# Three passes with the sample tile on its own, in place of two passes

**Profile.** The page is one execution under the profiler, slowest core; times in us unless marked ns, Lnnn a source line. Parts: engine busy times, 40 slices in busy tenths (PEclk is TensorE's granted clock), DMA queues, the critical chain, the costliest instruction groups (busy, mean ns, idle before and its releaser), DMA issues.

```text
span 2727.0 us, 18630 instructions
## 1 busy us (share of the span) xinstructions
PE 1843.5 (68%) x4703; PEld 915.7 (34%) x4703; DVE 1475.6 (54%) x3224; ACT 431.6 (16%) x978; POOL 1592.4 (58%) x1618
## 2 busy tenths in 40 slices
PE   6879893499889689777555655555655555565555
PEld 3567572144345335433222222222222222222222
DVE  1532348856666455878985444444444444444444
ACT  1211110142244312111110000100000010000000
POOL 0000001766666466676777777777777777777775
PEclk9766696799999899887777777777777777777777
DMA  6731044889978599888889998889989899999997
GB/s 195 208 74 43 1 170 143 301 331 352 343 241 268 205 374 355 326 301 282 288 305 342 323 318 310 317 316 344 317 310 320 314 317 323 312 316 314 322 316 258
DMA packets 266631, 757.64 MB, mean 278 GB/s; under 512 B 66687, under 2 KB 75155, under 8 KB 266560
## 3 DMA queue, kind: packets, MB, share of 16 engines
q0 software_dynamic: 184320, 671.17, 69.8%
q1 hardware_dynamic: 82248, 85.71, 9.5%
HBM read 745.97 MB, written 11.04 MB: 278 GB/s over the span
## 4 chain that ended last, share of the span: by engine, by line
POOL 38%; issue 19%; PE 6%; DVE 4%; DMA 3%; POOLq 1%; ACT 1%; DVEq 0%; ACTq 0%
POOL u_rows L701 21%; POOL v_rows L701 14%; PE ps L986 4%; DMA u_rows<-in_peer_u_dram,idx_u 2%; POOL idx_u L697 2%; DVE u_rows L1560 2%; PE ps L966 1%; POOL idx_v L697 1%; DMA v_rows<-in_peer_v_dram,idx_v 1%; PE ps L887 1%; POOLq L696 0%; DVE q_or_top L1479 0%; DVE q_or_top L1486 0%; DVE mixT L1480 0%; PE ps L935 0%
## 5 line engine op out<-in xcount | busy, mean ns | idle before, releaser
L986 PE MATMUL ps<-v_rows,diag 128*128 128x512 f32 x1920 | 1130.1, 751 | 741.1 <-ACT diag L1246 565.2
L1560 DVE CUSTOM_DVE_ANT_0 u_rows<-u_rows,tok_rows 128x1024 f32<-128x1024 f32 x640 | 746.8, 1223 | 688.4 <-DMA u_rows<-in_peer_u_dram,idx_u 680.2
L701 POOL DMA_INDIRECT u_rows<-in_peer_u_dram,idx_u x640 | 787.2, 1230 | 289.5 <-issue 161.9
L986 PEld LDWEIGHTS ps<-v_rows,diag 128*128 128x128 f32 x1920 | 455.2, 246 | 1392.0 <-issue 676.3
L701 POOL DMA_INDIRECT v_rows<-in_peer_v_dram,idx_v x640 | 690.3, 1079 | 270.3 <-issue 146.4
L697 POOL COPY idx_u<-idx 128x4 uint32 (+1 forms) x160 | 71.7, 448 | 457.6 <-DVE gates L1548 456.6
L1239 ACT ACTIVATE gelu<-dots 128x4 f32<-128x4 f32 x160 | 32.8, 205 | 1546.9 <-DVE dots L1560 1546.9
L1578 DVE SCALAR_TENSOR_TENSOR tok_rows<-v_rows,coef,tok_rows 128x1024 f32<-128x1024 f32 x160 | 205.9, 1287 | 112.2 <-DMA v_rows<-in_peer_v_dram,idx_v 100.8
L1246 ACT ACTIVATE diag<-ident,coef 128x128 f32<-128x128 f32 x480 | 157.5, 391 | 238.8 <-DVE coef L1568 238.8
L767 PE MATMUL ps<-wbuf,hT 128*128 128x512 f32 x400 | 175.8, 595 | 2.6 <-issue 2.6
L966 PE MATMUL ps<-hT,wbuf 128*128 128x256 f32 (+1 forms) x512 | 149.7, 448 | 2.3 <-ACT hT L1218 2.3
(11 more groups left out here) (173 smaller groups left out, 1166.3 us busy)
## 6 DMA issues: line engine op xcount, KB each, us to landing
wbuf<-in_w_in_dram SPq DMA_DIRECT2D x10, 2048.0 KB, 9.8
wbuf<-in_peer_wq_dram SPq DMA_DIRECT2D x8, 2048.0 KB, 12.1
u_rows<-in_peer_u_dram,idx_u POOLq DMA_INDIRECT x640, 5.8
v_rows<-in_peer_v_dram,idx_v POOLq DMA_INDIRECT x640, 5.8
tok_rows<-in_cache_k_dram SPq DMA_DIRECT2D x64, 128.0 KB, 2.8
wbuf<-in_w_out_dram SPq DMA_DIRECT2D x4, 2048.0 KB, 10.6
v_rows<-in_cache_v_dram SPq DMA_DIRECT2D x32, 256.0 KB, 6.5
work<-in_x_prompt_dram SPq DMA_DIRECT2D x7, 512.0 KB, 9.5
```

Source lines behind the costliest of these rows:

```text
L701: nc.gpsimd.indirect_dma_start(rows[:, half, k, :], None, table[0], bass.IndirectOffsetOnAxis(ap=stage[:, half, k:k + 1], axis=0)).then_in ...
L986: ins = pe.matmul(y_ps[:, 512 * j:512 * j + 512], diag[:, half, k, :], v_rows[:, half, k, 512 * j:512 * j + 512], start=(opens and k == 0) ...
L1560: ins = v.tensor_tensor_reduce(u_rows[:, half, k, :], u_rows[:, half, k, :], tok_rows[:, t % 2, :], 1.0, 0.0, ALU.mult, ALU.add, dots[:, h ...
```

**Timings so far.**

| | before |
|---|---|
| time, median of 3 runs | 2721.12 us (2711.57 to 2724.53) |
| span of the profiled execution | 2727.0 us |
| busy: TensorE, DVE, GpSimd, ScalarE | 68%, 54%, 58%, 16% |
| DMA | 757.64 MB, 278 GB/s over the span |
| gathers (queue q0) | 671.17 MB, 69.8% of the span of 16 DMA engines |

**Task.**

```python
h = rmsnorm(x); q, k, v, a, gate = split(h @ w_in)            # 1024 -> 5 x 512
att  = stick_breaking_attention(rmsnorm(q), rmsnorm(k), v)     # 8 heads of 64, strictly causal
       # prompt: over its own 512 keys; sample: over 512 cached keys per stream and its own 16
c    = silu(layernorm(dwconv31(a * sigmoid(gate))))            # 31 taps, 512 channels
x    = x + concat(att, c) @ w_out
hh   = rmsnorm(x); qh = hh @ peer_wq                           # 1024 -> 2048, 8 heads x 2 halves
sv, si = top16(qh . peer_keys)                                 # 128 keys for each half
picks  = top16 over the 16 x 16 sums of each head              # 8 x 16 = 128 experts for each token
y    = x + sum over picks of softmax(top) * gelu(hh . peer_u[e]) * peer_v[e]
```

**Change tried.** The first pass is now the first prompt tile alone, the second the sample tile alone, the third the last three prompt tiles. Expert work starts in the second pass: 30 groups are spread through it by a table of costs, and 34 through the third; 96 stay behind it. The order of the tiles in the expert work is 1, 0, 2, 3, 4. The sample attention no longer uses the expert buffers: keys go through three slots in the unused part of kT, turned keys into the unused columns of hT and mixT, values into v_sb, q_or_top and work. Its unit is now four of the eight streams for a pair of heads (8 units, z of 640 columns) in place of all eight streams with the first prompt tile beside them (4 units, 1536 columns). The first prompt tile has units of its own, four heads each, 512 columns. Convolution of each tile runs in its own pass. The weights are loaded three times.

```diff
 
 
 NT = 1 + SEQ // P
-PASSES = [[0, 1], [2, 3, 4]]
+PASSES = [[1], [0], [2, 3, 4]]
+FIRST, SAMPLE, REST = 0, 1, 2
+ORDER = [u for tiles in PASSES for u in tiles]
 TMAX = max(len(t) for t in PASSES) * P
 GATE, CONVA, KEY, VAL, QRY = 4, 3, 1, 2, 0
...
 
 COST = {"norm": 4, "proj": 7, "att": 6, "attsum": 5, "ln": 14, "outhalf": 8, "out": 9, "query": 6.5,
         "pickstep": 4.5, "pick": 4.5}
+SAMPLE_COST = {"att": 14, "attsum": 8, "ln": 8, "query": 3.5}
+IN_SAMPLE_PASS = 30
+
+
+def cost(it):
+
+    if it[0] in SAMPLE_COST and it[1] == SAMPLE:
+        return SAMPLE_COST[it[0]]
+    return COST.get(it[0], 0)
 
 
 def att_units(p):
 
-    return HEADS // 2 if p == 0 else HEADS
+    return {FIRST: HEADS // 4, SAMPLE: HEADS, REST: HEADS}[p]
 
 
 def plan():
 
     items = [("setup",)]
-    peers = [(t, g) for t in (0, 1) for g in range(NGRP)]
+    peers = [(e, g) for e in (0, 1) for g in range(NGRP)]
+    starts = []
     for p, tiles in enumerate(PASSES):
         n0 = p * WPP
+        starts.append(len(items))
         if p == 0:
             items += [("wload", 0), ("wload", 1)]
         items += [("norm", p, u) for u in tiles] + [("fence", "norm", p)]
@@ -72,8 +85,9 @@
         body.append(("projend", p))
         body.append(("fence", "proj", p))
         for h in range(att_units(p)):
-            if p == 0:
-                body += [("kturn", h, b) for b in range(DEC_B)]
+            if p == SAMPLE:
+                c, half = divmod(h, 2)
+                body += [("kturn", c, b) for b in range(4 * half, 4 * half + 4)]
             body.append(("att", p, h))
             if h >= 1:
...
         items += [("ln", p), ("fence", "att", p)]
         items += [("outhalf", p, u) for u in tiles] + [("wload", n0 + 7)]
         items += [("out", p, u) for u in tiles] + [("wload", n0 + 8), ("outend", p), ("fence", "out", p)]
-        early = [("pickstep", p, u, 0, k) for u in (tiles[:1] if p == 0 else tiles)
-                 for k in range(PICK_STEPS)]
+        early = [("pickstep", p, u, 0, k) for u in tiles for k in range(PICK_STEPS)]
         for m in range(UNITS):
             items.append(("query", p, m))
 
...
+                if n < len(PASSES) * WPP:
                     items.append(("wload", n))
         items += [("queryend", p), ("fence", "query", p)]
         for u in tiles:
-            if p == 0 and u != tiles[0]:
-                items += [("pickstep", p, u, 0, k) for k in range(PICK_STEPS)]
             items += [("pickstep", p, u, 1, k) for k in range(PICK_STEPS - 1)]
             items.append(("pick", p, u))
-            if u <= 1:
...
+                items.append(("peerload", ORDER.index(u)))
         items.append(("fence", "pick", p))
-
-
-    start = items.index(("pickstep", 0, 1, 0, 0))
-    costs = [COST.get(it[0], 0) for it in items[start:]]
-    out, done, spent = items[:start], 0, 0
-    for it, cost in zip(items[start:], costs):
-        out.append(it)
-        spent += cost
-        want = int(len(peers) * spent / sum(costs) + 1e-6)
-        for n in range(done, want):
-            if n:
-                t, g = peers[n - 1]
-                if g == 0 and t:
-                    out.append(("ysum", t - 1))
-                out.append(("add", t, g))
-            out.append(("dots",) + peers[n])
-        done = want
+    starts.append(len(items))
+
+    out, done = items[:starts[SAMPLE]], 0
+    for a, b, upto in ((starts[SAMPLE], starts[REST], IN_SAMPLE_PASS), (starts[REST], starts[-1], len(peers))):
+        stretch, before, spent = items[a:b], done, 0
+        total = sum(cost(it) for it in stretch)
+        for it in stretch:
+            out.append(it)
+            spent += cost(it)
+            want = before + int((upto - before) * spent / total + 1e-6)
+            for n in range(done, want):
+                if n:
+                    t, g = peers[n - 1]
+                    if g == 0 and t:
+                        out.append(("ysum", t - 1))
+                    out.append(("add", t, g))
+                out.append(("dots",) + peers[n])
+            done = want
     assert done == len(peers)
     out += [("peerload", 2), ("add",) + peers[-1]]
...
-        kTc = uflat[:, 0:4096].rearrange("p (b r k) -> p b r k", b=DEC_B, r=KR)
-        convS = uflat[:, 4096:4096 + CC * DEC_B * 46].rearrange("p (c b w) -> p c b w", c=CC, b=DEC_B)
-        o = 4096 + CC * DEC_B * 46
-
-        q_pairs = uflat[:, o:o + 1024].rearrange("p (c b h t) -> p c b h t", c=CC, b=DEC_B, h=2)
-        hist_rows = uflat[:, o:o + 1024].rearrange("p (a c) -> p a c", a=2)
-        tap_rows = uflat[:, o + 1024:o + 1536]
...
+        hflat = hT_all[:, :]
+        mflat = mixT_all[:, :]
+
+        def by_pass(flat, p):
+
+            t = len(PASSES[p]) * P
+            return flat[:, 0:DC * t].rearrange("p (c t) -> p c t", c=DC)
+
+        q_pairs = q_or_top[:, 0:1024].rearrange("p (c b h t) -> p c b h t", c=CC, b=DEC_B, h=2)
+        hist_rows = v_sb[:, 2:4, :]
+        convS = convP[:, :, HIST + P:HIST + P + DEC_B * (HIST + DEC_T)].rearrange("p c (b w) -> p c b w", b=DEC_B)
+        KC_SLOTS = 3
+        kc = [kT[:, :, (2 + s) * P:(3 + s) * P] for s in range(KC_SLOTS)]
+        kTc = [f[:, DC * P + 512 * s:DC * P + 512 * (s + 1)] for f in (hflat, mflat) for s in range(DEC_B // 2)]
+        vc = [t.rearrange("p (h r d) -> p h r d", h=2, r=KR) for t in (
+            v_sb[:, 2, :], v_sb[:, 3, :], v_sb[:, 4, :], q_or_top[:, 1024:1536],
+            work[:, 640:1152], work[:, 1792:2304], work[:, 2944:3456], work[:, 3456:3968])]
 
         xs = work[:, 0:2 * D].rearrange("p (a d) -> p a d", a=2)
         h2s = work[:, 2 * D:4 * D].rearrange("p (a d) -> p a d", a=2)
...
                     else:
                         sp.dma_start(conv_prompt[0, 0], src[P - HIST:P, :]).then_inc(turn_out[n % 2], 16)
 
-            def load_cache(c, what):
-                for b in range(DEC_B):
-                    if what == "k":
-                        if c >= 1:
-                            sp.wait_ge(kturn_mm, DEC_B * (c - 1) + b + 1)
-                        for h in range(2):
-                            sp.dma_start(kc[:, b, :, h, :],
-                                         cache_k[0, b, 2 * c + h].rearrange("(p r) d -> p r d", r=KR)
-                                         ).then_inc(kc_in[b], 16)
-                    else:
-                        if c >= 2 and b == 0:
-                            sp.wait_ge(att_o, c - 1)
-                        sp.dma_start(vc[:, c % 2, b, :, :, :].rearrange("p h r d -> p h (r d)"),
-                                     cache_v[0, b, 2 * c:2 * c + 2].rearrange("h (p r) d -> p h (r d)", r=KR)
-                                     ).then_inc(vc_in[c % 2], 16)
+            def load_keys(n):
+
+                c, b = divmod(n, DEC_B)
+                if n >= KC_SLOTS:
+                    sp.wait_ge(kturn_mm, n - KC_SLOTS + 1)
+                for h in range(2):
+                    sp.dma_start(kc[n % KC_SLOTS][:, :, HD * h:HD * h + HD],
+                                 cache_k[0, b, 2 * c + h].rearrange("(p r) d -> p r d", r=KR)
+                                 ).then_inc(kc_in[n % KC_SLOTS], 16)
+
+            def load_values(c, half):
+
+                if c >= 1:
+                    sp.wait_ge(att_o, unit(SAMPLE, 2 * (c - 1) + half))
+                for b in range(4 * half, 4 * half + 4):
+                    sp.dma_start(vc[b].rearrange("p h r d -> p h (r d)"),
+                                 cache_v[0, b, 2 * c:2 * c + 2].rearrange("h (p r) d -> p h (r d)", r=KR)
+                                 ).then_inc(vc_in[half], 16)
 
             def store_out(it):
...
-                elif kind == "projend" and it[1] == 0:
-                    load_cache(0, "v")
-                    load_cache(1, "v")
                 elif kind == "kturn":
-                    c, b = it[1:]
-                    if b == DEC_B - 1:
-                        if c + 1 < HEADS // 2:
-                            load_cache(c + 1, "k")
-                elif kind == "attsum" and it[1] == 0 and it[2] + 2 < att_units(0):
-                    load_cache(it[2] + 2, "v")
+                    n = nth(it) - 1 + KC_SLOTS
+                    if n < DEC_B * (HEADS // 2):
+                        load_keys(n)
+                elif kind == "attsum" and it[1] == SAMPLE and it[2] // 2 + 1 < HEADS // 2:
+                    load_values(it[2] // 2 + 1, it[2] % 2)
                 elif kind == "fence":
                     fence(sp, it[1], it[2])
+                    if it[1:] == ("proj", SAMPLE):
...
+                    for i in (0, 2, 1, 3):
+                        rows, c = slice(HD * (i % 2), HD * (i % 2) + HD), 2 * h + i // 2
+                        zi = z[:, i * P:(i + 1) * P]
+                        pe.matmul(zi, ident_b[:, :], masks[:, P:2 * P], start=(i == 0), stop=False,
                                   skip_group_check=True)
                         if i == 1:
 
-                            pe.wait_ge(first_scored, c + 1)
```

(143 more changed lines are left out.)

129 lines of the change are left out of this document (56 added, 73 removed).

**After the run.** The edit cost 4.0% of the run time.

| | before | after |
|---|---|---|
| time, median | 2716.35 us (4 runs, 2711.2 to 2724.53) | 2830.54 us (4 runs, 2828.69 to 2832.45) |
| ratio | | 1.0404, 95% interval 1.0377 to 1.0431 |
| span of the profiled execution | 2727.0 us | 2827.0 us |

What follows compares the result with a forecast made beforehand. The prediction took the kernel to be bound by a mix where the change acts. It summed 205 + 540 + 705 + 1267 = 2717 us, took 20 off for a higher clock, and gave 2697 us, range 2610 to 2790.

Steps and rivals of the forecast that it cites:

- The groups alone behind the passes take 1267 us and are not touched.: Tail after the passes: 96 expert groups at 13.2 us each take 1267 us, which the change leaves as it is.
- The first prompt tile is through its picks after 205 us.: New first pass: 200 of the old 455 us is sample attention; one tile needs more than half the other 255.
- The sample pass takes 540 us: New second pass: one-tile pass about 190 us, sample attention 200, and 30 groups filling idle slots at 5 us more each.
- Thirty groups fewer in the last pass give back 10 us each, so that it takes 705.: Last pass: removing 30 groups at 10 us a group makes it fall from 1005 to 705 us.
- starting point of 1005 us: Old second pass: taken as about 1005 us for 64 groups, 15.7 us each, after a first pass of about 455.
- 20 us less for a higher clock in the sample pass.: Sample pass: 20 us off the sum, for a higher clock when small sample products mix with expert products.
- The strongest way to the other side: Last pass held by TensorE and DVE: removed group gives back 7 us, sample pass pays 7; about 2850 us; slower 0.35.
- 140 us for the split: First two passes: 205 us plus 190 and 200 without groups, against about 455 for the old first pass.
- 150 us back from 30 groups: Groups moved from last to sample pass: each of 30 gives back 10 us there and costs 5 us here.

**Why the prediction was wrong.**

The main cause of the measured 114 us is one missing buffer. The changed kernel loads cached keys through three slots, while each unit of sample attention turns (transposes on TensorE) four keys in a row. The fourth key can only be asked for after the first turn of its own unit, and the kernel gives every engine its work in one order, so soon all of them stand until it lands: TensorE for 106 us between 300 and 650 us, 89 of them in eight waits, one for the fourth key of each of the eight units. With one slot more the kernel took 2732.7 us instead of 2830.5, and its wait for keys was 17.8 us; with four slots more it took 2734.4, and with 29 of the 32 key loads left out 2732.4. That leaves a difference to the kernel before of 0.2%, with an interval from no difference to 0.4% (the kernel before took 2725.1 us beside these runs and 2716.4 beside the changed kernel, so the slot is worth 98 us by the medians and 104 by the two ratios, 1.0404 and 1.002).

These are the key turns of the kernel before and of the kernel after, with the idle time ahead of them. Before, none of it is a wait for a load:

```profile
L792 PE MATMUL ps<-ident,tok_rows 128*128 128x128 f32 x128 | 29.3, 400 | 18.9 <-DVE u_rows L1616 13.9 <-ACT u_rows L1283 3.2 <-ACT q_or_top L1132 1.7
```

```profile
L821 PE MATMUL ps<-ident,kT 128*128 128x128 f32 x128 | 23.4, 325 | 108.3 <-DMA kT<-in_cache_k_dram 106.0
```

The expert gathers beside the keys enlarge the loss. With only one expert group in the sample pass the slot was worth 42 us (2846.9 us with three slots, one run, against 2805.1 with four), since an exposed load then held TensorE for 6.7 us at most and not for 16.1.

Point by point, what the prediction said and what was measured:

- *The groups alone behind the passes take 1267 us and are not touched.* Right: 1276 us after, 1287 before, when cut at the last gates.
- *The first prompt tile is through its picks after 205 us.* Right: 209 us, against the 457 us at which GpSimd got its first indices before. How these 205 us were made up was not tested.
- *The sample pass takes 540 us: a one-tile pass of 190, sample attention of 200, and 30 groups at 5 us more each.* This is the step that failed: 632 us, 92 of the 130 us between the 2697 us predicted and the profiled span of 2827. The term that was wrong is the sample attention: I carried it over at the price it had in the old pass, as work, and put the wait for its keys at nothing. Before, the keys had eight buffers and were asked for a whole unit of eight turns ahead, and TensorE never waited for a key load ahead of a turn; after, it did for 106 us. The diff showed three slots, a wait on the turn three back, and four turns in a row, and that was enough to see one exposed load in each of eight units. The rest of the 540 was near: with the fourth slot the pass took 525 us, and without 29 of the groups 363. So a group cost 5.6 us there and not 5, and the pass with its attention, put at 390, about 357.
- *Thirty groups fewer in the last pass give back 10 us each, so that it takes 705.* The result was right (710 us), but by luck, since two errors cancel. The price was too high: with four slots, 29 groups moved back into the pass made it 243 us longer, 8.4 us each, so 30 groups are worth 48 us less than was taken off. And the starting point of 1005 us was too high by about as much: the pass took 951 us with 63 groups, so some 959 with 64. It counted everything from 455 us on as the old last pass, though the first prompt tile's picks ran until 538 us, and these go with the first tile.
- *20 us less for a higher clock in the sample pass.* It should not have been a term. The granted clock of the sample pass did rise, from 0.72 with one group in it to 0.81 with 30 (four slots both times), but that is already in the 5.6 us of a group. In the changed kernel itself it was 0.75.
- *The strongest way to the other side: the last pass held by TensorE and DVE, with a time near 2850.* The time came close to this, but for another reason. The last pass took 710 us and not 795; the loss lay in the sample pass, where it was the wait for keys and not 7 us a group.

Why would the kernel have gained nothing even with enough slots, though its gathers start 250 us earlier? Because gathers did not set the end of the passes, and the split has a price. With one group in the sample pass and four slots the three passes end at 1521 us, against 1440 for two passes with the same 64 groups: 81 us for the split. TensorE's work in the first two of three passes (117 + 258 us busy) is that of the old first pass (395, of which 32 are the expert products of four groups) and 12 us more, but it takes 570 us instead of 538, without those four groups. In the first tile's pass TensorE is idle for 91 of 209 us, with nothing beside the serial chain to fill it. The waits up to 210 us of the kernel after show the chain:

```profile
POOL idx_u L728 <- DVE gates L1573: 203.7, 1, 203.7
...
ACT work L1139 <- PE ps L798: 23.0, 1, 23.0
DVE work L1401 <- PE ps L798: 22.0, 1, 22.0
...
PE ps L798 <- DMA wbuf<-in_w_in_dram: 14.7, 3, 7.0
...
DVE q_or_top L1501 <- PE ps L1013: 12.7, 9, 9.8
```

No single wait carries it, and which part of the 81 us goes to weights, chain or picks was not taken apart by a run. Placing 29 groups in the sample pass gives 81 us of span back (8.4 less 5.6 us for each group), so the two cancel, and the missing slot decides the result. The prediction had both: 140 us for the split (205 + 390 - 455) and 150 us back from 30 groups. Each was too high, and their difference was nearly right.

GpSimd's earlier start turned into waiting. These lines give its idle time ahead of the v gathers over the whole span, after and before:

```profile
L728 POOL COPY idx_v<-idx 128x4 uint32 (+1 forms) x160 | 34.2, 213 | 519.2 <-PE ps L1023 518.5
```

```profile
L697 POOL COPY idx_v<-idx 128x4 uint32 (+1 forms) x160 | 39.5, 247 | 99.0 <-PE ps L986 98.1
```

Nearly all of the 519.2 us is waiting until TensorE had used the rows before (L1023, the products that add v rows). With the fourth slot it was still 389.6 us, and with one group in the sample pass and three slots 90.7. So most of this waiting comes from spreading the groups thinner and not from the keys: the gathers can run only two groups ahead of the expert sums, and these stand where the order of items puts them.

The Trainium skill says in "DMA: Bandwidth & Descriptors", section "Issuing engines are not separate DMA queues", that DMAs started by the sync and the GpSimd engine run on the same 16 DMA engines and interleave. This case agrees as far as it shows it: the same key loads, issued by SyncE, took a median of 3.7 us to land with almost no gathers beside them and 9.9 with them, and the longest stall on one went from 6.7 to 16.1 us. SyncE issued four value loads just ahead of these key loads in both kernels, so the value loads alone do not make the 16 us.

**What to carry to other kernels.**

When a change moves loads to fewer buffers, count the consumers that run back to back before anything else can: with fewer slots than that count, one load in each batch is exposed in full, and where all engines follow one order it stops work that has nothing to do with it. One slot more took away 98 us here, and four more did no better. An earlier start of a stream is worth only the difference between what its work costs in the new place and in the old (here 5.6 against 8.4 us a group, 81 us for 29 groups), less what it costs to make that start possible (here 81 us too).

**What was not expected.**

The time that a load takes to land depended on its place more than on the load. The same 128 KB key load had a median of 2.8 us in the old pass, 3.7 in the new pass with one expert group and 9.9 with 30 (three slots both times). With four slots the sample pass with its 30 groups keeps the DMA engines busy for 0.92 of 525 us at 325 GB/s, as much as the groups alone behind the passes (0.90, 316 GB/s), while the sample attention before ran with TensorE busy for 201 of 240 us, a granted clock of 0.63 and a DMA share of 0.25 (105 to 345 us). So the expert work filled the DMA engines up to what the groups alone reach.

A stall costs more than the wait. With the three slots TensorE's own products in the sample pass were busy for 19 us more than with four, for the same 1816 products, at a mean granted clock of 0.75 against 0.81.
